# Eight neighbouring rows of the gate and up matrices on each partition

### What does this kernel compute?

```python
def moe_ffn(h, router_w, router_b, w_gate, b_gate, w_up, b_up, w_down, b_down):
    logits = (h @ router_w + router_b).astype(jnp.float32)
    top_v, top_i = lax.top_k(logits, EXPERT_TOP_K)          # 4 of 32
    top_w = jax.nn.softmax(top_v, axis=-1)
    comb = jnp.sum(jax.nn.one_hot(top_i, N_EXPERTS, dtype=jnp.float32) * top_w[..., None], axis=-2)
    y = jnp.zeros_like(h)                                   # h is (1, 256, 1024)
    for e in range(N_EXPERTS):                              # each matrix is 1024 x 1024 float32, 4 MB
        gt = jnp.minimum(h @ w_gate[e] + b_gate[e], SWIGLU_LIMIT)
        up = jnp.clip(h @ w_up[e] + b_up[e], -SWIGLU_LIMIT, SWIGLU_LIMIT)
        hid = (up + 1) * gt * jax.nn.sigmoid(SWIGLU_ALPHA * gt)
        y = y + comb[..., e:e + 1] * (hid @ w_down[e] + b_down[e])
    return y
```

### What does the change do?

Before, partition p of a slot holds rows p, 128 + p, 256 + p and so on of a gate or up matrix, eight pieces of 4 KB from eight places of the matrix. After, it holds rows 8p to 8p + 7, which are 32 KB in one run of memory; place k of partition p is row 8p + k. The down matrix is loaded as before. `gather` takes as block k the features 8q + k, q from 0 to 127, so its stationary operand is read from `h2` with a step of eight float32 elements (32 bytes) and not as 128 neighbours. `h2r` is another view of the same buffer. The number of instructions and the bytes moved stay the same.

```diff
             def load_matrix(e, kind, slot, odd):
                 dst = ring[:, slot, :].rearrange("p (k n) -> p k n", k=KC)
-                src = WEIGHTS[kind][bass.ds(e, 1), :, :].rearrange("a (k p) n -> p (a k) n", p=P)
+                rows = "a (k p) n -> p (a k) n" if kind == 2 else "a (p k) n -> p (a k) n"
+                src = WEIGHTS[kind][bass.ds(e, 1), :, :].rearrange(rows, p=P)
                 if kind == 2:
...
+            h2r = hT_t[:, :].rearrange("p (a q k) -> p a q k", a=TT, k=KC)
+
             def gather(gathering, done):
 
                 for k in range(KC):
                     o = PS[:, 1 + k // 4, P * (k % 4):P * (k % 4) + P]
                     for a in range(TT):
-                        last = M.matmul(o, h2[:, a, P * k:P * k + P], gathering[:, a, :], start=(a == 0), stop=(a == TT - 1))
+                        last = M.matmul(o, h2r[:, a, :, k], gathering[:, a, :], start=(a == 0), stop=(a == TT - 1))
                 last.then_inc(sem[done], 1)
```

### What does the profiler show before the change?

The page is one execution under the profiler, slowest core; times in us unless marked ns, Lnnn a source line. Parts: engine busy times, 40 slices in busy tenths (PEclk is TensorE's granted clock), DMA queues, the critical chain, the costliest instruction groups (busy, mean ns, idle before and its releaser), DMA issues.

```text
span 1457.7 us, 17682 instructions
## 1 busy us (share of the span) xinstructions
PE 1297.5 (89%) x7687; PEld 751.8 (52%) x7687; DVE 355.0 (24%) x616; ACT 141.1 (10%) x241; POOL 69.8 (5%) x113
## 2 busy tenths in 40 slices
PE   5999999999997988879788988888897988898787
PEld 3887779787544444435434444344443443444343
DVE  2283254536711111111111111111111011111113
ACT  0241300000310000000000000000000000000001
POOL 6000120102200000000000000000000000000000
PEclk9999999999999999999999999999999999999999
DMA  9834531419579999999999999990999999999991
GB/s 343 274 116 136 210 119 61 168 62 374 193 306 389 404 408 408 398 402 380 409 397 397 396 408 406 408 409 38 382 409 408 375 408 375 408 408 407 405 385 50
DMA packets 130851, 467.94 MB, mean 321 GB/s; under 512 B 4198, under 2 KB 6048, under 8 KB 130724
## 3 DMA queue, kind: packets, MB, share of 16 engines
q1 hardware_dynamic: 129444, 461.82, 81.7%
q0 software_dynamic: 1280, 4.21, 0.9%
HBM read 464.96 MB, written 1.06 MB: 320 GB/s over the span
## 4 chain that ended last, share of the span: by engine, by line
PE 87%; issue 7%; ACT 2%; DVE 2%; DMA 1%; SPq 0%; POOL 0%; DVEq 0%
PE PS L1392 33%; PE PS L1408 16%; PE PS L1110 10%; PE PS L1368 6%; PE PS L1375 4%; PE PS L1246 3%; PE PS L1055 2%; PE PS L1315 2%; PE PS L1400 2%; PE PS L1236 1%; ACT GAB_t L634 1%; PE PS L1217 1%; PE PS L1394 1%; PE PS L1302 1%; PE PS L1107 1%
## 5 line engine op out<-in xcount | busy, mean ns | idle before, releaser
L1392 PE MATMUL PS<-ring,GAB_t 128*64 128x256 f32 (+1 forms) x3072 | 481.0, 463 | 58.6 <-issue 40.8
L1392 PEld LDWEIGHTS PS<-ring,GAB_t 128*64 128x64 f32 x3072 | 230.6, 139 | 287.8 <-issue 209.7
L1408 PE MATMUL PS<-ring,PR_t 128*64 128x512 f32 x1056 | 241.0, 598 | 18.8 <-ACT PR_t L641 18.1
L1408 PEld LDWEIGHTS PS<-ring,PR_t 128*64 128x64 f32 x1056 | 78.6, 137 | 138.5 <-issue 134.4
L1110 PE MATMUL PS<-hT_t,ring 128*128 128x256 f32 x608 | 136.1, 380 | 0.6 <-DVE hT_t L716 0.6
L1110 PEld LDWEIGHTS PS<-hT_t,ring 128*128 128x128 f32 x608 | 113.7, 190 | 16.4 <-issue 1.1
L979 DVE TENSOR_SCALAR PR_t<-PS 128x512 f32<-128x512 f32 x32 | 22.1, 692 | 398.6 <-PE PS L1394 398.6
L1368 PE MATMUL PS<-QK_t,hT_t 128*128 128x128 f32 x512 | 81.7, 334 | 6.9 <-issue 6.9
L1368 PEld LDWEIGHTS PS<-QK_t,hT_t 128*128 128x128 f32 x512 | 80.3, 250 | 7.7 <-issue 7.7
L985 DVE TENSOR_SCALAR PR_t<-PS 128x256 f32<-128x256 f32 x64 | 27.2, 425 | 210.5 <-PE PS L1394 210.5
L957 DVE TENSOR_TENSOR PR_t<-PS,GAB_t 64x512 f32<-64x512 f32 x32 | 21.9, 684 | 213.5 <-PE PS L1408 213.5
(11 more groups left out here) (312 smaller groups left out, 880.1 us busy)
## 6 DMA issues: line engine op xcount, KB each, us to landing
ring<-in_exp_w_down SPq DMA_DIRECT2D x64, 2048.0 KB, 14.4
ring<-in_exp_w_gate SPq DMA_DIRECT2D x32, 4096.0 KB, 19.5
ring<-in_exp_w_up SPq DMA_DIRECT2D x32, 4096.0 KB, 16.5
ring<-in_w_ada SPq DMA_DIRECT2D x12, 2048.0 KB, 8.2
ring<-in_w_in SPq DMA_DIRECT2D x10, 2048.0 KB, 12.3
ring<-in_w_out SPq DMA_DIRECT2D x2, 2048.0 KB, 11.6
ring<-in_w_branch_b SPq DMA_DIRECT2D x1, 2048.0 KB, 13.9
ring<-in_w_branch_a SPq DMA_DIRECT2D x1, 2048.0 KB, 7.8
```

Of the source, the lines that this page charges most:

```text
L1392: last = M.matmul(o, x[:, s, :], quarters(w[:, s, :])[:, js, h, :], start=(s == 0), stop=False, tile_position=(0, 64 * h))
L1408: last = M.matmul(PS[64 * h:64 * h + 64, 3, :], hidT[:, q, 64 * f:64 * f + 64], w[:, 4 * (q // 2) + 2 * f + q % 2, 512 * h:512 * h + 512], ...
```

### What were the times without the change?

| | |
|---|---|
| time, median of 3 runs | 1464.71 us (1463.0 to 1466.01) |
| time of the profiled execution | 1459.56 us |
| its span | 1457.7 us |
| mean granted TensorE clock | 0.962 |
| TensorE matmuls (PE) busy | 1297.5 us (89%) |
| TensorE weight loads (PEld) busy | 751.8 us (52%) |
| VectorE, ScalarE, GpSimd busy | 355.0, 141.1, 69.8 us |
| moved by DMA | 467.94 MB, 130851 packets, 321 GB/s over the span |
| packets under 8 KB | 130724 |

### Did it help?

The kernel now needs 3.7% more time.

The kernel after took 1518.29 us, median of 4 runs (1511.22 to 1524.72), against 1463.86 us for the kernel before, median of 4: 1.037 times the time, 95% interval 1.031 to 1.043. It is slower by about 54 us. The profiled execution of after had a span of 1521.6 us, 63.9 us above that of before. Every ratio and interval in this document compares undisturbed runs of both kernels and is not the quotient of the medians given beside it.

The account below looks back on a forecast made before the run. The prediction took TensorE's chain as the bound: 1.7 us more a gather, over sixteen pairs and one further turn, made 29 us and 1494 us. It forecast 1490 us, range 1448 to 1522 us, with chance 0.53 for slower.

Parts of the forecast that it names:

- What bounds the stage: Expert part: TensorE's chain of matmuls sets the time, about 31 us an expert; transfers at 398 GB/s are paced by it.
- The strided load costs, and can't hide: Gather: weight load of about 108 ns and stream are about even, 116 ns an instruction, so a longer load shows.
- By how much: Gather: a load taking twice as long gives at least 6.9 us in place of 5.21 us, 1.7 us more.
- the row that it started from: Profile row of one gather before the change, 5.21 us, from which the added time was counted.
- the prediction's sum: Expert part: 1.7 us more a gather over sixteen pairs and one further turn makes 29 us, 1494 us.
- upper term: Gather: 108 ns added in full to each of 32 loads, 3.5 us a gather, 1523 us.
- The way in which it could have ended faster: Expert part: strided load free, long half of 32 pauses shrinks from 3.96 to 2.56 us; 22 us back, 1442 us.
- The fear on the other side: Weight transfers: partitions reading 32 KB apart could push the rate well under 398 GB/s, making it slower; no time given.
- The rule on lines: Gather's strided read: the skill page gives full rate only where successive accesses hit the same 16-byte line; no row showed it.

### Why the forecast had the direction right and the size too small

**The main cause.** The gather's weight loads, read at a step of 32 bytes, are the whole of the loss. With that step alone, weights loaded as before, the kernel took 1517.08 us, 1.0375 times the time; with the whole change 1518.29 us, 1.037 times; with the 32 KB runs alone 1461.56 us, 0.9995 times (0.9954 to 1.0035).

**What bounds the stage: right.** The prediction read the expert part as a chain on TensorE, with the transfers paced by it although they seemed to run without a gap at 398 GB/s. With the 32 KB runs alone the packets of the weights' queue took 35 us less in all (1156 in place of 1191 us) and a gate matrix landed after 17.9 us in place of 19.5, and the time didn't move. After 440 us TensorE waited for no transfer in any of these traces. A DMA share near 100% was no sign of the bound: the transfers were issued as soon as a slot was free and landed before they were needed.

**The strided load costs, and can't hide: right.** The prediction judged the load of 128 weight columns and the stream of 128 columns about even, so that a longer load sets the pace. The gather of a further turn, at the full clock before, went from 3.7 to 7.8 us.

**By how much: too small, in the first of two missed terms.** The prediction let the load take twice its time, 216 ns an instruction and 6.9 us a gather, and set that against one gather of 5.21 us, which gave 1.7 us a gather and 29 us in all. Over all 17 gathers the busy time went from 85.4 to 132.6 us: 47 us, 2.8 us a gather. That is 7.8 us for a strided gather and 5.0 us for one of before. So of the 1.1 us that the prediction lacked on each, 0.9 us is the price of the strided load and 0.2 us the row that it started from. The load itself grew from 192 to 336 ns, by 144 ns and not 108. And the strided gather gains nothing from the full clock: it took 7.53 us where it began at 0.50 and 7.67 us where the clock was 1.00 throughout. The gathers of before took 3.59 us at the full clock and up to 6.2 us behind a pause, so the change cost 4.1 us at a gather of the first kind and about 1.4 us at one of the second.

**The clock behind the gather: the second missed term.** No part of the prediction's sum had it. In the kernel after, the granted clock was 1.00 in the second half of a strided gather and fell to 0.58 at the start of the gate product, which took 8.78 us in place of 7.09. Such a slow gate product came in 7 of 17 places and makes 11.5 us of the 16.6 us by which the gate and up products grew; the other 5 us are hardly more than the 4.4 us by which these products differed with the 32 KB runs alone. Over the traces of all kernels, 20 of 51 strided gathers (steps of four and eight elements) had one behind them and none of 68 others (steps of one and two). Where each gather was done twice with neighbouring reads, it was longer than the strided one, but had an instruction every 120 ns once the clock was up, and not every 233 ns, and none of the 17 gate products behind it was slow in the one execution that was traced. So the second fall goes with the strided loads and not with the longer time; that the thin stream is what brings it is the likely reading, not a shown one.

**The sum.** In the two traces TensorE's busy time grew by 58.8 us. Its unexplained pauses after 440 us went from 84.4 us (40.8, 36.7 and 6.9) to 89.4 us (45.2, 42.2 and 2.0), 5 us more. Together 63.8 us, and the spans differ by 63.9 us. Between the medians of the separate runs the difference is 54 us. The prediction also had an upper term, the strided load added in full, 3.5 us a gather and 1523 us. The measured 1518.29 us is close to that, but by different parts: the gathers cost less, and the clock and the pauses, which that term didn't hold, made up most of the rest. That nearness is in part luck.

**The way in which it could have ended faster: didn't come.** The prediction's way to a faster kernel was a strided load that costs nothing beside shorter pauses, since longer runs relieve the DMA engines. The strided load wasn't free, and the pauses didn't shrink with longer runs: with the runs alone the pauses after 440 us were 84.0 us, against 84.4 us before, and the gathers were as before. The fear on the other side, that partitions reading 32 KB apart would slow the transfers, didn't come true either.

**The rule on lines.** With the gather at a step of two elements (8 bytes) the kernel took 1461.30 us, 1.000 times the time, and a weight load 197 ns; with four elements (16 bytes) 1517.93 us, 1.038 times, and 329 ns; with eight, 337 ns; with neighbours, 192 ns. The Trainium skill, page "SBUF — State Buffer", section "Door 1: The DMA port swizzle", says that reads keep their full rate while at least two of them fall in each 16-byte line. The runs agree with that for TensorE's float32 weight load on both sides of the threshold: at 8 bytes two reads share a line, at 16 bytes none do. The page also puts how far one can stride for free at 4 float32 elements; taken as a step of four, that didn't hold here, as that step had the whole loss.

### What carries over to other kernels?

Before a layout is changed for the sake of longer DMA runs, see whether the chain of waits has a wait for those transfers: here queues that looked full were only kept full by early issues, and transfers that were 3% quicker in packet time gave nothing. A layout of memory has to be paid for where its other index is read; here a weight load at a step of two float32 elements was as good as free, and one at four or eight took every instruction of 128 columns from about 115 to about 235 ns at the full clock. Count the clock too: look at what stands behind the stretch that became slower, as here the unchanged product behind it gave 11.5 us of the loss.

### What did the runs show of the hardware?

- The cost of the step is a threshold between 8 and 16 bytes (12 bytes weren't run): a weight load of 128 columns took 197 and 329 ns. And the strided gather takes 7.5 to 7.7 us, whether it begins at a granted clock of 0.50 or runs at 1.00 throughout, so that the clock is no help in it.
- A run of 32 KB on both sides goes as one packet: 64 matrices went from 65,536 packets of 4 KB to 8,192, and all the queue's bytes took 1156 us of packet time in place of 1191 us, 3% less.
- Behind a strided gather with a pause of TensorE just before or in it, the granted clock was down again in the next product in 20 of 44 places, to between 0.50 and 0.61 over its first 3 us; behind the 7 strided gathers without such a pause it stayed at 1.00.
- With 1,088 more instructions on TensorE (6% more in the whole kernel) its unexplained pauses rose from 84.4 to 115.6 us. That they are waits for instructions was not tested.
